# ScalarE's page work two slots later in its program, beside a paged attention and an expert mixer

### Which function is being tuned?

```python
def one_seq(args):                       # mla_sample, one sample
    qi, ckv_i, kpe_i, pages = args
    ckv_all = jnp.concatenate([cache_ckv[pages].reshape(past, D_LATENT), ckv_i], axis=0)
    kpe_all = jnp.concatenate([cache_kpe[pages].reshape(past, D_ROPE), kpe_i], axis=0)
    k = mla_keys(ckv_all, kpe_all, w_uk, g_k)
    sc = jnp.einsum('qhd,khd->hqk', qi, k).astype(jnp.float32) * scale
    sc = jnp.where(mask[None], sc, -jnp.inf)
    p = jax.nn.softmax(sc, axis=-1).astype(ckv_all.dtype)
    o_lat = jnp.einsum('hqk,kc->qhc', p, ckv_all)
    return jnp.einsum('qhc,chv->qhv', o_lat, w_uv)
```

```python
act = jax.nn.gelu(jnp.einsum('thkd,td->thk', u_tab[ids], hb), approximate=False)
return jnp.einsum('thk,thkd->td', g * act, v_tab[ids])
```

### What does the change do?

ScalarE takes the squares of a bank three slots behind TensorE's slot for it (before: one), and copies a transposed page two slots later than before. The chain of a sample starts two slots later (one for the last sample); some of its steps get other distances, and the product with a sample's pages is split over two slots, except for the last sample. The work itself stays the same, and so does the slot `TAIL` of what follows.

```diff
+STEPS = {13: 17, 16: 20, 19: 25}
+LAST_STEPS = {3: 2, 4: 3, 6: 5, 8: 7, 10: 9, 12: 11, 13: 12, 16: 15, 19: 18}
...
-        end = [page_slot[(q + 1) * NT - 1] + PAGE_LAG for q in range(TS)]
-        ending = lambda x, behind: [q for q in range(TS) if end[q] + behind == x]
-        TAIL = end[-1] + 20
+        end = [page_slot[(q + 1) * NT - 1] + PAGE_LAG + (2 if q < TS - 1 else 1) for q in range(TS)]
+        ending = lambda x, behind: [q for q in range(TS) if end[q] + (STEPS if q < TS - 1 else LAST_STEPS).get(behind, behind) == x]
+        weighing = lambda x: [(q, range(0, NT)) for q in ending(x, 12) if q == TS - 1] + [
+            (q, range(NT // 2 * half, NT // 2 * half + NT // 2)) for half in range(2) for q in ending(x - half, 12) if q < TS - 1]
+        TAIL = end[-1] + 19
...
-                for q in ending(x, 12):
-                    pe.wait_ge(exped_p, q + 1)
-                    pe.wait_ge(shared, q + 1)
-                    for t in range(NT):
+                for q, tiles in weighing(x):
+                    if tiles[0] == 0:
+                        pe.wait_ge(exped_p, q + 1)
+                        pe.wait_ge(shared, q + 1)
+                    for t in tiles:
                         to = psO[32 * (t % 4):32 * (t % 4) + 32, :]
                         pe.matmul(to, s[:, t, :], page_rows((q * NT + t) % NPG), start=(t < 4), stop=(t >= NT - 4 and t % 4 != 0), skip_group_check=True)
-                    pe.matmul(psO[0:32, :], s[0:TS, NT, :], L["ckv_new"][:, :], start=False, stop=True, skip_group_check=True).then_inc(weighed, 1)
+                    if tiles[-1] == NT - 1:
+                        pe.matmul(psO[0:32, :], s[0:TS, NT, :], L["ckv_new"][:, :], start=False, stop=True, skip_group_check=True).then_inc(weighed, 1)
...
-                for g, j in bank_at.get(x - 1, ()):
+                for g, j in bank_at.get(x - 3, ()):
                     page_squares(g, j)
-                if x == page_slot[0] - 2:
+                if x == page_slot[0]:
                     page_copy(0)
-                if x in page_at:
-                    g = page_at[x]
+                if x - 2 in page_at:
+                    g = page_at[x - 2]
```

### Where does the old version spend its time?

How to read it: one execution, slowest core, us unless ns; L and a number is a source line. 1 busy time by engine, 2 the same in 40 slices (tenths; PEclk the granted TensorE clock), 3 DMA queues, 4 the chain that set the end, 5 groups by cost and what they waited for, 6 DMA issues and landing times.

```text
span 2868.7 us, 37305 instructions
## 1 busy us (share of the span) xinstructions
PE 2405.4 (84%) x11913; PEld 1658.5 (58%) x11913; DVE 2107.9 (73%) x4074; ACT 922.9 (32%) x3629; POOL 1436.6 (50%) x1212
## 2 busy tenths in 40 slices
PE   5999997979989976869999999989899879993343
PEld 3999996874458843436555555655556546562120
DVE  4665886976562248988778888778878768888687
ACT  3431103233340012114444444434454425440010
POOL 1121331230011116766677676866767657776565
PEclk8999998989899998989999999999999989995566
DMA  6325766552036579999889898988979799999998
GB/s 198 90 73 149 219 198 165 131 175 68 4 95 200 180 267 365 397 389 372 309 298 402 291 389 287 374 335 298 394 247 388 263 357 350 337 346 356 403 360 310
DMA packets 384641, 776.51 MB, mean 271 GB/s; under 512 B 49401, under 2 KB 198986, under 8 KB 384409
## 3 DMA queue, kind: packets, MB, share of 16 engines
q0 software_dynamic: 154736, 563.00, 53.1%
q1 hardware_dynamic: 208426, 186.49, 20.8%
q10 hardware_dynamic: 21284, 24.63, 2.7%
HBM read 744.85 MB, written 29.37 MB: 270 GB/s over the span
## 4 chain that ended last, share of the span: by engine, by line
PE 21%; issue 12%; another core or an unknown queue 12%; DMA 8%; POOL 4%; SPq 4%; DVE 3%; ACT 2%; POOLq 0%; ACTq 0%; DVEq 0%
PE mix_pair L2179 13%; DMA mix_u<-in_peer_u,mix_ids 4%; POOL mix_v L2092 2%; POOL mix_u L2085 2%; DMA all_shared<-in_peer_keys 1%; PE mix_pair L2194 1%; PE mix_pair L2102 1%; PE mix_pair L2131 1%; SPq L2042 1%; DVE mix_acc L2570 1%; DVE mix_u L2670 1%; DMA pag_kpe<-in_cache_kpe 1%; SPq L2041 1%; PE mix_pair L2163 1%
## 5 line engine op out<-in xcount | busy, mean ns | idle before, releaser
L2179 PE MATMUL mix_pair<-pag_wx,pag_ckvT 128*128 128x384 f32 (+3 forms) x3072 | 991.5, 470 | 59.9 <-issue 35.4
L2179 PEld LDWEIGHTS mix_pair<-pag_wx,pag_ckvT 128*128 128x128 f32 x3072 | 575.6, 195 | 362.8 <-issue 93.6
L2092 POOL DMA_INDIRECT mix_v<-in_peer_v,mix_ids x512 | 623.8, 1218 | 280.3 <-issue 165.8
L2085 POOL DMA_INDIRECT mix_u<-in_peer_u,mix_ids x512 | 602.5, 1177 | 310.8 <-issue 149.4
L2670 DVE CUSTOM_DVE_ANT_0 mix_u<-mix_u,mix_h 128x1024 f32<-128x1024 f32 x512 | 622.3, 1215 | 154.4 <-DMA mix_u<-in_peer_u,mix_ids 123.7
L2570 DVE SCALAR_TENSOR_TENSOR mix_acc<-mix_v,mix_coef,mix_acc 128x1024 f32<-128x1024 f32 x452 | 578.0, 1279 | 0.0
L2392 ACT ACTIVATE mix_pair<-mix_pair 128x128 f32<-128x128 f32 x1024 | 269.7, 263 | 507.1 <-PE mix_pair L2179 299.0
L386 POOL CAST inp_w_hi<-inp_w 128x1024 fp32r<-128x1024 f32 x73 | 111.5, 1527 | 380.5 <-DMA inp_w<-in_w_in 292.1
L2392 ACT ACTIVATION_READ_ACCUMULATOR mix_pair<-mix_pair 128x1 f32 x1024 | 191.7, 187 | 0.0
L386 POOL CAST mrg_w_hi<-mrg_w 128x1024 fp32r<-128x1024 f32 x24 | 29.5, 1229 | 311.2 <-DMA mrg_w<-in_w_br_a 277.0
L2194 PE MATMUL mix_pair<-mix_v,mix_diag 128*128 128x512 f32 x224 | 118.7, 656 | 58.8 <-DMA mix_v<-in_peer_v,mix_ids 39.5
(11 more groups left out here) (538 smaller groups left out, 4322.0 us busy)
## 6 DMA issues: line engine op xcount, KB each, us to landing
inp_w<-in_w_in SPq DMA_DIRECT2D x72, 512.0 KB, 4.6
pag_ckv<-in_cache_ckv SPq DMA_DIRECT2D x88, 256.0 KB
mrg_w_ada<-in_w_ada SPq DMA_DIRECT2D x16, 1024.0 KB
chs_wq<-in_peer_wq SPq DMA_DIRECT2D x11, 1024.0 KB
all_shared<-in_cache_ckv SPq DMA_DIRECT2D x40, 256.0 KB
keep_proj<-stp_out ACTq DMA_DIRECT2D x32, 260.0 KB, 3.1
ada_w_ada<-in_w_ada SPq DMA_DIRECT2D x4, 2048.0 KB, 9.9
stp_st<-in_state_ssm POOLq DMA_DIRECT2D x8, 1024.0 KB, 7.4
```

The lines of the kernel that those rows point to most:

```text
L2085: pool.indirect_dma_start(u[:, x % UR, :], None, u_rows, bass.IndirectOffsetOnAxis(at, 0)).then_inc(u_in[x % UR], 16)
L2092: pool.indirect_dma_start(v[:, y % VR, :], None, v_rows, bass.IndirectOffsetOnAxis(at, 0)).then_inc(v_in[y % VR], 16)
L2179: last = pe.matmul(to, ckvT[:, g % 2, k, :], wx[:, k, lo:hi], start=(k == 0), stop=(k == KL - 1))
```

### How long did it take before?

| | before |
|---|---|
| time, median of 3 runs | 2846.71 us (2836.11 to 2857.16) |
| profiled execution | 2870.41 us, span 2868.7 us, granted TensorE clock 0.91 |
| TensorE (PE) busy | 2405.4 us, 84% |
| VectorE (DVE) busy | 2107.9 us, 73% |
| ScalarE (ACT) busy | 922.9 us, 32% |
| GpSimd (POOL) busy | 1436.6 us, 50% |
| HBM over the span | 270 GB/s |

### What happened to the run time?

The kernel now needs 2.6% more time.

The change made the kernel slower: 2924.33 us in the median of 10 runs (2892.5 to 2937.23), against 2848.89 us before; the ratio is 1.0262, with a 95% interval from 1.0218 to 1.0306, so about 75 us. Medians here count every run, while ratios leave out runs that lie over 1.5% above the shortest of their kernel, which is why the two can differ for a kernel whose runs lie far apart. The two profiled executions took 2870.41 us before, 21.5 us above the median of its runs, and 2926.59 us after; so their spans differ by 56 us, less than the medians.

What follows compares the result with a forecast made beforehand. The prediction took TensorE to bound the page stretch: 2847 us, less 55 us of idle time and clock won back, plus 27 us for the later release of page buffers, gave 2819 us, range 2760 to 2880 us.

Steps and rivals of the forecast that it cites:

- TensorE bounds the stretch: Where cached pages are worked through beside expert rows: TensorE busy 270 to 281 us per 300 us, VectorE 234 to 246.
- The extra lead: ScalarE's two further slots: should remove most of VectorE's 62.6 + 39.0 us waits for gelu and square-root steps; gain 55 us.
- a slack that is used up: From page product's end to next page group's use, 20 us for six to seven slots; three slots later costs up to 60 us.
- VectorE can run on meanwhile: At the seven sample ends VectorE continues while pages arrive late, so 27 us of up to 60 us is charged.
- The sum: Whole kernel: 2847 us, less 55 us gained, plus 27 us for the later page release, gives 2819 us.
- The way to the slower side: Transfers 9 us late at all seven ends, TensorE at lower clock, unable to run ahead: about 2880 us; slower by over 1%: 0.25.

### Why was the prediction wrong?

The main cause of the slowdown is the later release of the page buffers. The change ends the product of a sample's weights with its pages three slots later, and only that product frees the buffers into which pages 24 and on are loaded. With this delay put into the kernel before, without ScalarE's shift, it took 2898.35 us, 1.0178 of the time before; with the product put back at its old slot and ScalarE's shift kept (its copies and squares of pages two slots later), the ratio was 0.9999. With the product made to read weights that stand still, so that it released nothing, the changed kernel came down from 1.0262 to 0.9994 of the time before and the kernel before by 0.7%, which leaves 56 us of the 75 for the release (36 to 75 by the intervals). TensorE waited 64.4 us for pages between 1340 and 2540 us, against 20.5.

- *TensorE bounds the stretch, VectorE does not.* This fits all runs. In the run with the product at its old slot VectorE's waits for ScalarE's small steps were 24.1 us, against 101.6 before, and the time was not shorter (ratio 0.9999; 15.8 us above by the medians).
- *The extra lead takes most of those waits away, and half of TensorE's idle time and a little of its clock come back, 55 us.* This is the first step that failed. In the changed kernel the waits went only from 101.6 to 75.3 us. And where they did go, nothing came back: VectorE's wait moved to the gathered u rows of the mixer (67.1 to 108.3 us) and ScalarE's to VectorE's dots (59.6 to 119.5 us). VectorE's waits were the sign that it was ahead of TensorE: of TensorE's 98 us of idle time before, its waits for VectorE's softmax steps were only 12.1 us, while 35.4 us before the matmuls of the pages' keys have no releaser in the profile. Nor was any clock won: it was granted at 0.94 in the page stretch, 0.96 before, and TensorE was busy 11 us longer there for the same work.
- *Three slots cost about 9 us of a slack that is used up, at each of seven ends, up to 60 us.* The mechanism was right, and its full size was near: 56 us go away with the release. The slack was read at one end; before, TensorE waited at only three of the seven. At the one read, near 1998 us before and 2017 after, it came to the place 10.7 us sooner after the product's end and waited 13.4 us longer.
- *VectorE can run on meanwhile, so 27 us are charged.* This is the second step that failed: the term was half of the 56 us measured. VectorE does not bound the stretch, so its running on could not win back TensorE's halt, and the engines ahead stopped too: when TensorE stood 14.67 us for pages at 2017 us, GpSimd stood 20.35 us for a buffer of v rows, the mixer's other gathered rows, that TensorE had to free by adding the row in it. In the changed kernel its waits of this kind rose from 39.5 to 207.9 us, and VectorE's for u rows from 67.1 to 111.5. How much of a halt is paid is not shown: with the delay alone the page waits grew by 83.5 us and the time by 50.
- *The sum* was 2847 - 55 + 27; the runs make it 2849 + 56, and some 19 us more whose size and cause are open. The way to the slower side, 2880 us, named the right thing, transfers that come late and a TensorE that comes back at the lower clock, with too little weight.

At the sample end read closely the transfer took 19.3 us before and 19.4 after, from the first load's issue to the use of the pages, while the gathers of the expert rows held most of the DMA engines' time (72.6% against 29.1% for the page queue's packets in that stretch). The page "DMA: Bandwidth & Descriptors" of the Trainium skill says under "Issuing engines are not separate DMA queues" that transfers started by different engines run on the same 16 DMA engines and interleave; this trace agrees, as the two shares of the 16 engines add up to about the whole (101.7%).

The Trainium skill's page "Perfetto Trace Analysis" says under "Optimization Strategy" that a gap that keeps coming back on the engine that should be full can mean too few buffers. By that rule the waits at the ends of the samples are a lack of free page buffers; the trace agrees, since with buffers that come free without the product these waits fell to 1.2 us in the changed kernel and its ratio to 0.9994. No run here added buffers.

### What carries over to other kernels?

Before a step is moved later, look for what it frees, and count the time from its end to the first use of the refilled buffer against the time of the refill, at every place where it frees something; a wait for that transfer that is already in the trace, even of 1.28 us, says that there is no slack at that place. A wait of an engine that is ahead need not be time to be won: here it moved to the next thing that was late. A discount on a halt of the bounding engine, for the lead of another one, needs a row of its own: here it was taken without one, and the release cost 56 us in place of 27.

### What was not expected of the hardware?

The time from the end of the product that frees the buffers to the issue of the first page load varied widely. It was 0.8 us before at the sample end near 1978 us (1977.78 to 1978.53) and 3.4 us after at the same end; after, at the product's end at 2159.4 us, the load was issued only at 2179.14, 19.8 us later, and a copy of ScalarE that had stood for 19.26 us began within 0.1 us of it:

```profile
2179.14 0.00 SPq L2045 DMA_DIRECT2D all_shared<-in_cache_ckv  x1
...
2179.24 0.60 ACT L2386 ACTIVATE pag_ckvT<-mix_pair 128x512 f32<-128x512 f32 x1 [19.26 <-remote]
```

The timeline of all engines names no engine of the core as the releaser ("remote"), and no run here tells what it was. In the chain of work that ended last, the page of the profile puts 12% of the span before and 22% after down to "another core or an unknown queue". The pages were used 7.6 us after that issue, at 2186.73, behind a wait of 10.49 us; with an issue at 2160 us and the same 7.6 us they would have been there before TensorE came to the place at 2176.2 us (an estimate), so this one wait of the six may come from the late issue alone. Over the seven ends the time from the product to SyncE's first issue behind it adds up to 24 us before and 43 after, in one execution of each.

The kernel with the product at its old slot and ScalarE's shift kept lay from 2823.92 to 2905.2 us in 10 runs, where the kernel before on the same chip stayed between 2824.59 and 2864.25 in 16. The changed kernel itself did not lie so far apart (2892.5 to 2937.23 us), so this is not shown to come from ScalarE's later order.
